# Narrow input weights first, from ScalarE's queue, and a root of a constant as ScalarE's first operation

## The chip, the core and the metric

The kernel runs on one core of a Trainium2 chip. The metric is the device time of one execution in microseconds (us). The core's engines work side by side and meet through semaphores: TensorE (PE: matmuls; PEld: the loading of their stationary operand), VectorE (DVE), ScalarE (ACT), GpSimd (POOL) and SyncE (SP), whose work here is to issue transfers. Transfers are carried by 16 DMA engines that all queues share.

## What is computed

One step of a hybrid encoder layer in float32: a root-mean-square norm of the rows `x`, one wide input projection, from which a state-space branch and a sparse-attention branch are made, their gated sum, and a mixture of experts behind it. The rows are 512 of a prompt and 8 x 16 of running streams, 640 of 1024 columns. What matters here is the head of it:

```python
def rmsnorm(x, g):
    y = x * lax.rsqrt(jnp.mean(x * x, axis=-1, keepdims=True) + EPS)
    return y * g

h = rmsnorm(x, norm_mix_g)
proj = h @ w_in                                  # 1024 x 9064
z, xbc, dt_raw, q, k, v, qi, ki, wi, g = jnp.split(proj, split_points, axis=-1)
```

Of these columns k, v, ki, wi and dt (256, 72 and 32 columns, 360 in all) are the narrow input weights, the entry `("small",)` of the kernel.

## The kernel before

The 640 rows are five tiles of 128 rows (`NT = 5`), four of the prompt and one of the streams (`SMP`). Every engine has one instruction stream, written out by hand in this order, with explicit semaphores; nothing is reordered by a scheduler. The order of loads of weights stands in `ring.order`: `("small",)` is its first entry, three transfers (`cols(K0, 256)`, `cols(KI0, 72, SKI)`, `cols(DT0, 32, SDT)`) into slot 2 of `wring`; then `("wqi",)`, one transfer of 512 columns, and then `("q", 0)` in 16 pieces. SP's function `chunks(upto_key)` issues the entries from `sent[0]` on until a key.

SP's stream at the start (L981 to L999): tile 0 of the rows into `xtm[:, 0]`, five small parameter transfers into `par`, tile 1, then `chunks(("small",))`, tiles 2 and 3, the tile of the streams, six rows of parameters (five of them spread over all partitions), then `("wqi",)` and `("q", 0)`.

For each tile ScalarE waits for its transfer (`tile_loaded`), squares the rows and sums the squares (L2086), waits for VectorE's mean plus EPS (`row_var`, L2696) and takes the root (L2088). After tile 0 it copies the turned parameters out of PSUM (L2079). VectorE takes the reciprocal, refines it in four small steps (L2682 to L2685) and scales the rows (L2700). TensorE turns the scaled tile (L1595), VectorE multiplies it by the gain into `hT` (L2707). TensorE's own stream is: turns of tile 0, turns of tile 1, kv product of tile 0 (L1622), turns of tile 2, kv product of tile 1, and so on. The first kv product waits for all three parts of `("small",)` (`slot_loaded[2]` at 48). Behind the last kv product come the products with `("wqi",)` (L1591) and the rest of the kernel, all of it in order.

ScalarE's functions work from tables that an instruction of its own loads (ACT_TABLE_LOAD); the program has one wherever the next function isn't in the loaded table.

Of the kernel before, what the change touches and what calls it, by code (L numbers as in the profile page):

```python
# [16 lines left out]
ACT = mybir.ActivationFunctionType  # L17
# [300 lines left out]
def hybrid_layer(nc, x_prompt, x_sample, cache_k, cache_v, cache_kidx, state_conv, state_ssm,  # L318
# [9 lines left out]
    ring = Ring(4)  # L328
# [35 lines left out]
    with ExitStack() as ctx:  # L364
        def sb(name, shape, dtype=F32):
            return ctx.enter_context(nc.sbuf_tensor(name, shape, dtype))

        def sem(name):
            return ctx.enter_context(nc.semaphore(name))
# [5 lines left out]
        ones = sb("ones", [P, P])  # L375
# [174 lines left out]
        nothing = ssq[:, 5, 7:8]  # L550
# [14 lines left out]
        slot_loaded = [sem(f"slot_loaded{i}") for i in range(4)]  # L565
# [3 lines left out]
        dve_chain, pool_chain = sem("dve_chain"), sem("pool_chain")  # L569
# [18 lines left out]
        def wait_full(eng, key):  # L588

            b, n, _, _ = banks.job[key]  # L590
            eng.wait_ge(full[b], n)

        def release(ins, key):

            ins.then_inc(free[banks.job[key][0]], 1)

        def wait_read(eng, key, short=0):

            b, _, _, n = banks.job[key]
            eng.wait_ge(free[b], n - short)  # L600

        def slot(key):
            s = ring.job[key][0]
            if key == ("wso", 1, 0):
                return oTf[:, 0:4096].rearrange("p (k n) -> p k n", k=KD)
            if key in SUMMED:
                return wflat[:, 4096 * s:4096 * s + 2048].rearrange("p (k n) -> p k n", k=KD)
            return wring[:, s, :, :] if s < 3 else hTf[:, 0:4096].rearrange("p (k n) -> p k n", k=KD)
# [345 lines left out]
        def _(sp):  # L954
            def chunks(upto_key):

                while sent[0] < len(ring.order):
                    key, user, parts = ring.order[sent[0]]
                    if user:
                        wait_full(sp, user)  # L960
                    for part, src in parts:
                        sp.dma_start(part(slot(key)), src).then_inc(slot_loaded[ring.job[key][0]], 16)
                    sent[0] += 1
                    if key == upto_key:
                        return
# [12 lines left out]
                sp.dma_start(dst, a_rows[tt, HG * g:HG * (g + 1), :].rearrange("(o i h) l -> o i (h l)", o=1, i=2)  # L978
                             .broadcast_to([P, 2, 512])).then_inc(decays_loaded[decays_load(g, tt)[0]], 16)

            sent = [0]  # L981
            sp.dma_start(xtm[:, 0, :], x_prompt[0, 0:P, :]).then_inc(tile_loaded[0], 16)
            for lo, hi, i, src in ((0, 96, 0, conv_w.rearrange("w (c p) -> (w c) p", p=P)),
                                   (96, 120, 0, conv_b.rearrange("(c p) -> c p", p=P)),
# [3 lines left out]
                sp.dma_start(par[lo:hi, i, :], src).then_inc(params_loaded, 16)  # L988
            for tt in range(1, SMP):
                sp.dma_start(xtm[:, tt, :], x_prompt[0, tt * P:(tt + 1) * P, :]).then_inc(tile_loaded[tt], 16)  # L990
                if tt == 1:
                    chunks(("small",))
            sp.dma_start(xtm[:, SMP, :], x_sample.rearrange("b q d -> (b q) d")).then_inc(tile_loaded[SMP], 16)
            for dst, src in ((a_row[:], A_log), (dtb_row[:], dt_bias), (dsk_row[:], D_skip),
                             (brow[:, 0:MG], b_router_group), (brow[:, MG:MG + NE], b_router_expert)):
# [105 lines left out]
            for tt in range(NT):  # L1101
                src = x_prompt[0, tt * P:(tt + 1) * P, :] if tt < SMP else x_sample.rearrange("b q d -> (b q) d")
# [970 lines left out]
        def _(act):  # L2073
            fn = nc.scalar.activation

            def copy(key, out, in_):

                wait_full(act, key)
                release(fn(out, in_, ACT.Copy), key)  # L2079


            for tt in range(NT):
                act.wait_ge(tile_loaded[tt], 16)
# [1023 lines left out]
```

## Time and profile before

| what | us |
|---|---|
| median of three runs | 1440.05 |
| lowest and highest run | 1435.79, 1441.82 |
| the profiled execution, span from its first to its last instruction | 1436.9 |
| TensorE busy in the span | 1313.0 (91%) |
| VectorE, ScalarE, POOL busy | 850.7, 506.8, 234.7 |

The page gives no time of the profiled execution but its span. A row of a timeline has the start and the duration of an instruction, or of like ones merged (x2), in us from the span's start, and in brackets how long the engine had stood idle and what ended that. A transfer appears twice: the issue on its queue (SPq), and the landing, counted from the issue's start.

### The profile page before, as it was taken

How to read it: one execution, taken by the hardware profiler on the slowest of the kernel's cores; microseconds unless marked ns; L12 is line 12 of the kernel's file. 1: busy time of each engine (PE TensorE's matmuls, PEld its weight loads, DVE VectorE, ACT ScalarE, POOL GpSimd, SP SyncE). 2: the span in 40 equal slices, each digit the busy share in tenths (PEclk: the TensorE clock that was granted, in tenths of full speed). 3: DMA queues.
4: the chain of work that ended last, by engine and by line, in shares of the span. 5: the costliest groups of instructions: out<-in, count | busy, mean ns of one | idle time of the engine just before them, and what ended most of it. 6: DMA issues, size and time to landing. Idle time of an engine off the chain costs nothing. (4 is left out here: it accounts for less than half of the span.)

```text
span 1436.9 us, 19590 instructions
## 1 busy us (share of the span) xinstructions
PE 1313.0 (91%) x7122; PEld 883.9 (62%) x7122; DVE 850.7 (59%) x1794; ACT 506.8 (35%) x1187; POOL 234.7 (16%) x334
## 2 busy tenths in 40 slices
PE   7999999899999999999989999999999889878770
PEld 5565667667676676776567776677755545544440
DVE  4248888689899898898855743743324522211105
ACT  2144133764654755634756521100011211111112
POOL 2000000230330330321640000000000033222210
PEclk9999999999999999998999999999999889998995
DMA  8413326336335435343039629032055489999965
GB/s 272 133 30 59 96 99 177 100 91 189 122 98 173 131 112 145 113 143 101 2 79 200 201 70 230 1 117 87 31 188 223 178 346 413 415 416 415 414 255 224
DMA packets 148691, 247.48 MB, mean 172 GB/s; under 512 B 40052, under 2 KB 107364, under 8 KB 139668
## 3 DMA queue, kind: packets, MB, share of 16 engines
q1 hardware_dynamic: 137524, 215.10, 44.9%
q0 software_dynamic: 11072, 31.12, 6.2%
q8 instruction: 58, 0.95, 0.3%
q14 instruction: 37, 0.30, 0.1%
HBM read 216.50 MB, written 36.88 MB: 176 GB/s over the span
## 5 line engine op out<-in xcount | busy, mean ns | idle before, releaser
L713 PE MATMUL psum<-hT,wring 128*128 128x320 f32 x1024 | 288.8, 435 | 2.6 <-ACT wring L689 2.2
L713 PEld LDWEIGHTS psum<-hT,wring 128*128 128x128 f32 x1024 | 192.8, 190 | 85.2 <-ACT wring L689 4.3
L713 PE MATMUL psum<-wring 128*128 128x320 f32 x768 | 217.4, 433 | 0.0
L713 PEld LDWEIGHTS psum<-wring 128*128 128x128 f32 x768 | 145.8, 190 | 61.3 <-ACT wring L689 0.9
L1595 PE MATMUL psum<-ident,arena 128*128 128x128 f32 (+3 forms) x950 | 137.8, 285 | 25.6 <-ACT arena L2079 7.5
L1595 PEld LDWEIGHTS psum<-ident,arena 128*128 128x128 f32 (+3 forms) x950 | 105.8, 143 | 77.8 <-issue 56.8
L689 ACT ACTIVATE wring<-psum 128x320 f32<-128x320 f32 (+2 forms) x140 | 50.1, 381 | 173.9 <-PE psum L713 173.3
L2955 DVE TENSOR_TENSOR arena<-psum,arena 128x128 f32<-128x128 f32 x32 | 9.3, 292 | 152.6 <-ACT arena L2242 152.6
L2079 ACT ACTIVATE arena<-psum 128x512 f32<-128x512 f32 (+8 forms) x155 | 72.3, 520 | 75.1 <-PE psum L1595 48.7
L689 ACT ACTIVATE arena<-psum 128x320 f32<-128x320 f32 x48 | 21.0, 438 | 193.5 <-PE psum L779 158.4
L1843 PE MATMUL psum<-wring,arena 128*64 128x256 f32 x512 | 64.3, 407 | 17.1 <-issue 14.9
L2276 DVE SCALAR_TENSOR_TENSOR arena<-arena,pc 128x664 f32<-128x664 f32 x72 | 74.2, 1031 | 2.6
L1283 POOL DMA_DIRECT2D x_rows<-arena x5 | 2.7, 548 | 401.8 <-ACT arena L2235 401.8
L2763 DVE MAX8 ssq<-arena 128x8 f32<-128x1040 f32 (+3 forms) x80 | 66.5, 831 | 1.7
L2242 ACT ACTIVATE arena<-psum 128x128 f32<-128x128 f32 x32 | 8.9, 278 | 164.5 <-PE psum L1843 154.7
L2766 DVE MATCH_REPLACE8 arena<-ssq,arena 128x1040 f32<-128x1040 f32 (+3 forms) x80 | 65.2, 815 | 0.0
L1843 PEld LDWEIGHTS psum<-wring,arena 128*64 128x64 f32 x512 | 41.7, 147 | 35.8 <-issue 20.5
L779 PE MATMUL psum<-arena,wring 128*128 128x320 f32 x212 | 61.7, 432 | 0.0
L1306 POOL DMA_INDIRECT y_rows<-arena,slot_row x32 | 32.4, 1014 | 175.2 <-ACT arena L2250 151.3
L1278 POOL TENSOR_TENSOR arena<-arena 128x128 f32<-128x128 f32 (+3 forms) x64 | 44.3, 721 | 55.2 <-DVE arena L2492 55.2
L1859 PE MATMUL psum<-arena 128*64 128x512 f32 x216 | 51.3, 593 | 0.4 <-ACT arena L2244 0.4
L779 PEld LDWEIGHTS psum<-arena,wring 128*128 128x128 f32 x212 | 39.9, 189 | 17.4 <-issue 0.8
(396 smaller groups left out, 2155.4 us busy)
## 6 DMA issues: line engine op xcount, KB each, us to landing
wring<-in_w SPq DMA_DIRECT2D x32, 1024.0 KB
arena<-in_w SPq DMA_DIRECT2D x54, 512.0 KB
wring<-in_w_in SPq DMA_DIRECT2D x25, 1024.0 KB, 5.4
oT<-in_w SPq DMA_DIRECT2D x12, 1024.0 KB
arena<-a_rows SPq DMA_DIRECT2D x20, 512.0 KB, 3.9
hT<-in_w SPq DMA_DIRECT2D x10, 1024.0 KB
arena<-in_w SPq DMA_DIRECT2D x10, 1024.0 KB
arena<-in_state_ssm SPq DMA_DIRECT2D x16, 512.0 KB, 7.4
```

Source lines behind the costliest of these rows:

```text
L689: ins = nc.scalar.activation(v, bank(key + (n,))[:, a:b], ACT.Copy)
L713: ins = nc.tensor.matmul(o[:, 0:TH], wt[:, k, :], rows[:, k, :], start=n in (1, 5, 2) and k == 0, stop=k == 3, skip_group_check=True)
L779: ins = nc.tensor.matmul(o[:, 0:TH], wt[:, k, :], rows, start=n in (1, 5, 2) and k == 0 and c == 0, stop=k == 3 and c == len(chunks_of(key ...
L1278: nc.gpsimd.tensor_tensor(sm[:, u % SMS, 0:w], sm[:, u % SMS, 0:w], rinv[:, u % SMS:u % SMS + 1].broadcast_to([P, w]), ALU.mult).then_inc( ...
L1306: pool.indirect_dma_start(y_rows[:, :], bass.IndirectOffsetOnAxis(ap=slot_row[:, e:e + 1], axis=0), ysl[e % RS], None, bounds_check=4 * T ...
L1595: return nc.tensor.transpose(out, in_, ident[0:rows, 0:rows])
L1843: ins = mm(pbank(2 + e % 2)[h * SLOTS:(h + 1) * SLOTS, 0:FF].rearrange("p (c f) -> p c f", c=2), hgT[:, e % 2, k, :], w13[e % XS][:, :, k, ...
L1859: ins = mm(pbank(4 + e % 2)[m * SLOTS:(m + 1) * SLOTS, :], heT[:, e % 2, k, :], w2s[e % XS][k][:, HD2 * m:HD2 * (m + 1)], start=k == 0, st ...
L2079: release(fn(out, in_, ACT.Copy), key)
L2276: ins = stt(out=a, in0=r[:, w:w + 664], scalar=cw_col[:, w, ct:ct + 1], in1=a, op0=ALU.mult, op1=ALU.add)
L2763: link(nc.vector.max(top8, scores))
L2766: link(nc.vector.match_replace(scores, top8, scores, TAKEN))
```

## The change

SP no longer issues `("small",)`: its list starts at the second entry (`sent = [1]`), and the call behind tile 1 is gone. ScalarE issues the three parts, as the first thing in its stream, onto its own queue and with the same semaphore. Between the first part and the second it waits until POOL has written `ones` (`pool_chain` at 2) and takes the square root of one column of it into `nothing`, a column that no one reads before it is written again.

```diff
--- before.py
+++ after.py
@@ -978,7 +978,7 @@
                 sp.dma_start(dst, a_rows[tt, HG * g:HG * (g + 1), :].rearrange("(o i h) l -> o i (h l)", o=1, i=2)
                              .broadcast_to([P, 2, 512])).then_inc(decays_loaded[decays_load(g, tt)[0]], 16)
 
-            sent = [0]
+            sent = [1]
             sp.dma_start(xtm[:, 0, :], x_prompt[0, 0:P, :]).then_inc(tile_loaded[0], 16)
             for lo, hi, i, src in ((0, 96, 0, conv_w.rearrange("w (c p) -> (w c) p", p=P)),
                                    (96, 120, 0, conv_b.rearrange("(c p) -> c p", p=P)),
@@ -988,8 +988,6 @@
                 sp.dma_start(par[lo:hi, i, :], src).then_inc(params_loaded, 16)
             for tt in range(1, SMP):
                 sp.dma_start(xtm[:, tt, :], x_prompt[0, tt * P:(tt + 1) * P, :]).then_inc(tile_loaded[tt], 16)
-                if tt == 1:
-                    chunks(("small",))
             sp.dma_start(xtm[:, SMP, :], x_sample.rearrange("b q d -> (b q) d")).then_inc(tile_loaded[SMP], 16)
             for dst, src in ((a_row[:], A_log), (dtb_row[:], dt_bias), (dsk_row[:], D_skip),
                              (brow[:, 0:MG], b_router_group), (brow[:, MG:MG + NE], b_router_expert)):
@@ -2078,6 +2076,11 @@
                 wait_full(act, key)
                 release(fn(out, in_, ACT.Copy), key)
 
+            for i, (part, src) in enumerate(ring.order[0][2]):
+                act.dma_start(part(slot(("small",))), src).then_inc(slot_loaded[2], 16)
+                if i == 0:
+                    act.wait_ge(pool_chain, 2)
+                    fn(nothing, ones[:, 0:1], ACT.Sqrt)
 
             for tt in range(NT):
                 act.wait_ge(tile_loaded[tt], 16)
```

ScalarE, the head of its stream, before; `ssq` holds the sums of squares and the roots, `pc` the turned parameters, and the names in brackets are semaphores:

```order
L2086 ACT_TABLE_LOAD
L2086 ACTIVATE arena,ssq<-arena 128x1024 [waits tile_loaded0]
L2088 ACT_TABLE_LOAD
L2088 ACTIVATE ssq<-ssq 128x1 [waits row_var]
L2079 ACTIVATE pc<-psum 128x128 [waits full0]
```

The same place with the change, where line numbers are 3 higher or 2 lower than before:

```order
L2080 DMA wring<-in_w_in 128x8x256
L2083 ACT_TABLE_LOAD
L2083 ACTIVATE ssq<-ones 128x1 [waits pool_chain]
L2080 DMA wring<-in_w_in 128x8x72
L2080 DMA wring<-in_w_in 128x8x32
L2089 ACTIVATE arena,ssq<-arena 128x1024 [waits tile_loaded0]
L2091 ACTIVATE ssq<-ssq 128x1 [waits row_var]
L2077 ACTIVATE pc<-psum 128x128 [waits full0]
```

Three issues and one root stand ahead of the first square now, and one of the two table loads is gone.

SP's queue from the last of the small parameters on, before:

```order
L988 DMA arena<-in_norm_moe_g 8x128
L990 DMA arena<-in_x_prompt 128x1024
L962 DMA wring<-in_w_in 128x8x256
L962 DMA wring<-in_w_in 128x8x72
L962 DMA wring<-in_w_in 128x8x32
L990 DMA arena<-in_x_prompt 128x1024 x2
L993 DMA arena<-in_x_sample 128x1024
```

And with the change:

```order
L988 DMA arena<-in_norm_moe_g 8x128
L990 DMA arena<-in_x_prompt 128x1024 x3
L991 DMA arena<-in_x_sample 128x1024
L994 DMA a_row<-in_A_log 128x32
```

The tiles stand together there, with no weights between them; everything behind follows directly.

## Rows read from the trace of the kernel before

**Rows 1.** The page's first line: the span.

```profile
span 1436.9 us, 19590 instructions
```

**Rows 2.** Timeline, start to 40 us: start, duration, engine, line, operation, [idle before <-releaser].

```profile
0.80 1.28 ACT L2086 ACT_TABLE_LOAD   x1 [0.80 <-PEq L3096]
...
1.49 0.20 POOL L1154 MEMSET ones<- 128x128 f32 x1
...
4.72 1.06 ACT L2086 ACTIVATE arena<-arena 128x1024 f32<-128x1024 f32 x1 [2.63 <-DMA arena<-in_x_prompt]
...
5.89 1.28 ACT L2088 ACT_TABLE_LOAD   x1
7.18 0.20 ACT L2088 ACTIVATE ssq<-ssq 128x1 f32<-128x1 f32 x1
...
7.52 1.06 ACT L2086 ACTIVATE arena<-arena 128x1024 f32<-128x1024 f32 x1
...
10.45 0.75 DVE L2700 TENSOR_SCALAR arena<-arena,ssq 128x1024 f32<-128x1024 f32 x1
...
15.95 0.75 DVE L2700 TENSOR_SCALAR arena<-arena,ssq 128x1024 f32<-128x1024 f32 x1
```

**Rows 3.** The same timeline, TensorE: turns of tile 1, then kv products.

```profile
11.25 1.57 PEld L1595 LDWEIGHTS psum<-ident,arena 128*128 128x128 f32 x8 [0.49 <-DVE arena L2700]
...
12.81 0.55 PEld L1622 LDWEIGHTS psum<-wring,hT 128*128 128x128 f32 x2
...
13.02 6.08 PE L1622 MATMUL psum<-wring,hT 128*128 128x360 f32 x16
...
19.81 5.01 PE L1622 MATMUL psum<-wring,hT 128*128 128x360 f32 x16
```

**Rows 4.** Busy time by stretch: PE, PEld, DVE, ACT, POOL, clock, DMA share, GB/s.

```profile
40.00:57.00 17.00, 17.00 (x42) 7.79 (x41) 8.03 (x12) 3.18 (x5) 1.60 (x3) 1.00 0.82 232
```

**Rows 5.** Timeline of SP's queue in narrow windows: start and duration of single issues.

```profile
0.81 0.41 SPq L982 DMA_DIRECT2D arena<-in_x_prompt  x1
...
3.25 0.36 SPq L990 DMA_DIRECT2D arena<-in_x_prompt  x1
...
3.65 0.43 SPq L962 DMA_DIRECT2D wring<-in_w_in  x1
...
4.13 0.58 SPq L962 DMA_DIRECT2D wring<-in_w_in  x1
...
4.75 2.67 SPq L962 DMA_DIRECT2D wring<-in_w_in  x1
...
7.45 2.64 SPq L990 DMA_DIRECT2D arena<-in_x_prompt  x1
```

**Rows 6.** DMA issues, same windows: KB, us to landing; tiles 0 and 1, weights 1 and 3.

```profile
arena<-in_x_prompt SPq DMA_DIRECT2D x1, 512.0 KB, 3.9
...
arena<-in_x_prompt SPq DMA_DIRECT2D x1, 512.0 KB, 4.1
...
wring<-in_w_in SPq DMA_DIRECT2D x1, 1024.0 KB, 6.7
...
wring<-in_w_in SPq DMA_DIRECT2D x1, 128.0 KB, 7.1
```

**Rows 7.** DMA packets: 7.2 to 8.2 (weights), 11.6 to 13.9 (tiles), 42.5 to 44.8 (two queues).

```profile
DMA packets 372, 0.38 MB, mean 381 GB/s; under 512 B 0, under 2 KB 372, under 8 KB 372
...
DMA packets 236, 0.87 MB, mean 378 GB/s; under 512 B 24, under 2 KB 24, under 8 KB 236
...
q1 hardware_dynamic: 16, 1.05, 144.6%
q0 software_dynamic: 16, 0.03, 4.5%
```

**Rows 8.** Busy time by stretch, columns as in rows 4; the next to last is DMA's share.

```profile
4.50:5.50 1.00, 0.00 (x0) 0.00 (x0) 0.00 (x0) 0.78 (x1) 0.79 (x3) 1.00 0.55 161
...
16.00:19.00 3.00, 3.00 (x12) 1.83 (x11) 2.60 (x8) 1.00 (x2) 0.00 (x0) 1.00 0.07 9
```

## The prediction

> **What bounds the kernel now.** I read the page's first line for the span [rows 1], then the timeline of the first 45 us, because everything that the diff touches lies there, then the issues of SP's queue one by one and their landings, and last the packets of each queue. The profiled execution's span is 1436.9 us; the page gives no other time for it, so the sum below is made against this span. The three runs shown are 1435.79, 1440.05 and 1441.82 us, so that execution lies 3.2 under the median, and I carry a difference in the start over to the median as it is.
>
> The start is a chain. The first row tile (`xtm[:, 0]`) is issued by SP at 0.81 and lands 3.9 later, at 4.71 [rows 5, 6]; ScalarE, idle until then, starts its square at 4.72, loads a second table from 5.89 for 1.28, and only then takes the root [rows 2]. The second tile's square starts at 7.52 [rows 2], just behind that tile's landing at 3.25 + 4.1 = 7.35 [rows 5, 6] and two small copies. VectorE scales tile 1 from 10.45 for 0.75 [rows 2], TensorE turns it from 11.25 for 1.57, that is until 12.82, and at 12.81 the first weight load of the kv product of tile 0 stands directly behind [rows 3]. The narrow weights (`("small",)`) had landed by 4.75 + 7.1 = 11.85 [rows 5, 6], so they had 1.0 us to spare.
>
> From 12.81 on TensorE is what everything hangs on: kv products of 6.08, of 5.01 and so on follow one another with only turns between [rows 3], and from 40 to 57 us TensorE is busy for 17.00 of 17.00 [rows 4]. VectorE has scaled tile 2 by 15.95 + 0.75 = 16.7, and TensorE is at the first kv product until 13.02 + 6.08 = 19.1 [rows 2, 3]: tiles 2 and later are early enough already. So one number decides: **when the kv product of tile 0 can start**. All later work waits on semaphores behind it, none on a clock, so a shift there is taken to move the end by as much.
>
> **The change part by part.**
>
> *The root first.* The order shows one table load ahead of the square instead of one ahead of the square and one ahead of the root. That the square runs under the root's table without a load is in the trace: the second tile's square at 7.52 follows the root with no load between [rows 2]. Removed from tile 0's path: the load, 1.28. Added: one root on 128x1, 0.20 by the row of the other root [rows 2], and the load at the head; both fall into ScalarE's idle time between 0.80 + 1.28 = 2.08 and 4.72. Its wait is for `ones`, written by POOL at 1.49 + 0.20 = 1.69 [rows 2], so it is over early. Behind that wait on ScalarE stand two DMA issues and then the square of tile 0, for which VectorE and TensorE wait.
>
> *Three issues on ScalarE.* On SP they took 0.43, 0.58 and 2.67 [rows 5]. On ScalarE, starting at 0.80, with load and root (1.28 + 0.20) counted in full between them, they end at 0.80 + 0.43 + 1.48 + 0.58 + 2.67 = 5.96; if the load runs beside the issues and the third is as quick as the second, at about 2.7. The square of tile 0 so starts between its tile's landing (below, 5.05) and 5.96, instead of 4.72. Against the 1.28 saved that leaves tile 0 earlier by nearly 1 us or by nothing. I take the middle; it decides little, because tile 1 comes next on that path, and it hangs on its own landing at 7.35.
>
> *Three issues taken from SP.* The 3.7 us of them and the 2.64 that the issue of tile 2 then stood [rows 5] are gone, so tiles 2, 3 and the sample tile are issued some 4 to 6 us earlier. By the 19.1 above this buys nothing: they were early enough. What it changes is that those three tiles now ask for the DMA engines at the same time as the narrow weights.
>
> *What the weights meet on the DMA engines.* Here the sum lies. The engines were already full: while the first weights or the tiles flow, rows show 381 and 378 GB/s at 1 KB and 4 KB a packet [rows 7]. A tile of 512 KB is so 1.39 us of all engines; the first weight part (1024 KB) 2.75; the other two parts landed 11.85 - 10.35 = 1.50 after the first [rows 5, 6]. Together, five tiles and the weights are 6.95 + 2.75 + 1.50 = 11.2 us of data. Tile 0 shows what lies around the data: it landed 3.9 after issue, 1.39 of it data, 2.51 not. If no gap is left, the last of all this lands at 0.81 + 2.51 + 11.2 = 14.5.
>
> Who is last depends on how two queues share an engine. The trace has one place where POOL's queue and SP's run together: from 42.5 to 44.8 us, 16 packets of one and 16 of the other, though 0.03 MB stand against 1.05 [rows 7]. So they take turns by packets, whatever the size. By the shapes a tile is 128 packets of 4 KB, 8 for each of 16 engines, 40 for five; each part of the weights is 1024 packets (1 KB, 288 B, 128 B), 64 for each engine, 192 in all. Taking turns, the five tiles are through when 40-odd of the 192 are, and the weights come last: at 14.5 instead of 11.85. Their spare time was 1.0, so the kv product starts at 14.5 instead of 12.81, **1.7 later**. Tile 0 gets 8 weight packets of 2.75/64 = 0.043 between its own, lands 0.34 later, at 5.05, and tile 1 likewise at 7.7; turns of tile 1 end near 13.0, before the weights.
>
> The Trainium skill, "DMA: Bandwidth & Descriptors", section "Queues, rings and completion order", says that each engine goes round the queue rows that have work and changes at a packet's end; the 16 against 16 of [rows 7] agree. The section "Issuing engines are not separate DMA queues" speaks against the change: issuing from a second engine saves issue time alone. By that the sum is what I have, with no gain in bandwidth from the second queue.
>
> Below, the bound is a start with nothing lost: the square of tile 1 at 7.35 instead of 7.52 is 0.17, and the first kv product, 6.08 against 5.01 for the next, could lose its extra 1.07 if TensorE is busy earlier: together -1.2. Above, the bounds are the last two rivals. The forecast is **+1.7: 1440.05 + 1.7 = 1441.7** (1438.6 in the profiled execution's own terms).
>
> **The rivals.**
>
> 1. *The weights get their share by bytes, or ahead of the tiles.* Tile 1 then stays the bound, and the time is 1.2 less at best, 1438.8. For it: in the hole from 4.5 to 5.5 us the engines are busy for 0.55 [rows 8], and the early weights fill it. Against it: the 16 to 16 of [rows 7].
>
> 2. *An issue on one queue holds back the other's.* SP's issue of tile 2 stood 2.64 behind the weights on its own queue [rows 5]; if what held it is shared by the queues, SP's issue of tile 1 at 3.25 waits for ScalarE's third until 5.96. Tile 1 lands 2.7 later, at 10.06, its square starts there instead of at 7.52, and the kv product 2.5 later: 1442.6. The Trainium skill, "Perfetto Trace Analysis", section "DMA Instruction — HWDGE (DVE, Sync)", describes the descriptor generator as shared and locked by one issuer at a time; no row of this trace shows two such issuers at once.
>
> 3. *ScalarE stands behind its own third issue.* If that issue ends only when the first part has drained, which the turns delay to about 14.5 - 1.5 - 0.7 = 12.3, the square of tile 0 starts 7.6 late; less 1.28 this is 6.3, and tile 1 follows: 1446.3. For it: the 2.67 of the third issue and the 2.64 behind it. Against it: on SP the third issue was over at 7.42, 2.9 before the first part landed [rows 5, 6].
>
> 4. *The weights starve, the other side.* With 192 packets against 40, they could go on losing turns to what SP sends next, the six parameter rows and the 2048 KB of `("wqi",)`: 2.1 MB at 378 GB/s is 5.5 more, and about 0.8 for the first packets behind it. They would land near 20.8, and the kv product would start 8.0 late: 1448.0. It decides from a start 7.2 late on. Against it: from 16 to 19 us, when those parameter rows passed, the engines were busy for only 0.07 [rows 8], and in such a hole the rest of the weights, 2 us or so, goes through.
>
> That the change doesn't do what it says is ruled out for the table by the order, and for the queue too.
>
> **How the numbers follow.** Forecast 0.45; rival 1 0.22; rival 2 0.15; rival 3 0.11; rival 4 0.07. The range runs from rival 1 to rival 3, 1438.8 to 1446.3, with 1 to 2 us at either end for the spread of the runs: 1437 to 1447. Measurement of this kernel can tell about 0.5%, 7.2 us, from no change. Only rival 4 is past it: slower 0.07. Faster needs 7.2 us that the start doesn't have, 0.02 for what I don't see; same 0.91.
>
> **What would show it.** In the profile after: one table load at the head of ScalarE's timeline and none before the root of tile 0; the third weight part landing behind 13, and TensorE idle between the turns of tile 1 and the first kv product (forecast); no such idle time and a start at 12.7 or before (rival 1); SP's issue of tile 1 later than 3.25 or longer than 0.36 (rival 2); a square of tile 0 after 6 though the tile has landed (rival 3); weights landing after 17 (rival 4). The forecast is wrong if kv products or what follows takes up or adds to the shift.

## The result and the profile after

The changed kernel takes 1448.98 us (median of five runs, 1446.85 to 1451.03) against 1440.05 for the kernel before, shown beside it. The ratio is 1.0062, with a 95% interval of 1.0048 to 1.0076. So it is slower by some 8.9 us, outside the range of the prediction. The profiled execution of the changed kernel is 10.5 us longer than the one of [rows 1]:

```profile
span 1447.4 us, 19590 instructions
```

The time is lost in the first 30 us. ScalarE's timeline of the changed kernel (columns as in [rows 2]):

```profile
0.80 0.46 ACTq L2080 DMA_DIRECT2D wring<-in_w_in  x1
1.29 1.28 ACT L2083 ACT_TABLE_LOAD   x1 [1.29 <-PEq L3099]
1.72 3.42 ACTq L2080 DMA_DIRECT2D wring<-in_w_in  x2
2.58 0.20 ACT L2083 ACTIVATE ssq<-ones 128x1 f32<-128x1 f32 x1
5.18 1.06 ACT L2089 ACTIVATE arena<-arena 128x1024 f32<-128x1024 f32 x1 [2.40 <-DMA arena<-in_x_prompt]
...
6.55 0.20 ACT L2091 ACTIVATE ssq<-ssq 128x1 f32<-128x1 f32 x1 [0.22 <-DVE ssq L2699]
...
10.09 1.06 ACT L2089 ACTIVATE arena<-arena 128x1024 f32<-128x1024 f32 x1 [1.14 <-DMA arena<-in_x_prompt]
```

The aim of the root is met: one table load stands at the head, none between the square of tile 0 and its root, and that root comes at 6.55 instead of 7.18 [rows 2]. The square of tile 0 starts at 5.18, just behind the issues (1.72 + 3.42 = 5.14). Then the gain is gone: the square of tile 1 starts at 10.09 instead of 7.52, and the bracket names its transfer.

TensorE in the same stretch, weight loads first, then products (as [rows 3]):

```profile
13.47 1.57 PEld L1593 LDWEIGHTS psum<-ident,arena 128*128 128x128 f32 x8 [3.26 <-DVE arena L2703]
20.86 0.50 PEld L1620 LDWEIGHTS psum<-wring,hT 128*128 128x128 f32 x2 [5.83 <-DMA wring<-in_w_in]
...
20.87 7.57 PE L1620 MATMUL psum<-wring,hT 128*128 128x360 f32 x16 [5.42 <-DMA wring<-in_w_in]
...
29.15 5.01 PE L1620 MATMUL psum<-wring,hT 128*128 128x360 f32 x16
```

The weight loads of tile 1's turns end at 15.04. They then stand still for 5.8 us, and the matmuls for 5.4, until the narrow weights are there, and the first kv product starts at 20.87 instead of 13.02: 7.85 late. It also takes 7.57 instead of 6.08. Its length adds 1.49, and the second kv product is 9.34 late (29.15 against 19.81).

When the transfers land (DMA issues in narrow windows, as [rows 6]: KB, us from issue to landing): the three parts, issued at 0.80, 1.72 and 2.17, and tile 1, issued at 3.62:

```profile
wring<-in_w_in ACTq DMA_DIRECT2D x1, 1024.0 KB, 7.8
...
wring<-in_w_in ACTq DMA_DIRECT2D x1, 288.0 KB, 12.9
...
wring<-in_w_in ACTq DMA_DIRECT2D x1, 128.0 KB, 18.7
...
arena<-in_x_prompt SPq DMA_DIRECT2D x1, 512.0 KB, 6.4
```

The smallest part is the last by far: it lands at 2.17 + 18.7 = 20.87. Tile 1 lands at 10.02 instead of 7.35.

Packets by queue (packets, MB, share of the 16 engines), q1 being SP's queue and q10 ScalarE's; a pair from 8 to 12.5 us, one from 13.5 to 18, one from 18.5 to 20.5:

```profile
q1 hardware_dynamic: 445, 1.63, 92.7%
q10 hardware_dynamic: 443, 0.12, 12.1%
...
q1 hardware_dynamic: 801, 0.43, 30.9%
q10 hardware_dynamic: 742, 0.10, 15.0%
...
q1 hardware_dynamic: 397, 0.80, 102.5%
q10 hardware_dynamic: 79, 0.01, 3.1%
```

This is the larger part of the loss in six rows. While SP sends tiles, the two queues move 445 and 443 packets: one each in turn, but 1.63 MB against 0.12. From 13.5 to 18 SP sends mainly the rows of parameters, and the turns stay nearly even, 801 to 742. ScalarE's 742 packets are 46 for each engine in 4.5 us, one in 0.097 us on average. The third part lands 6.25 after the second (20.87 against 1.72 + 12.9 = 14.62). By then some 400 of its 1024 packets have passed: the trace has 2487 of ScalarE's queue up to 14.62, of which the first two parts are 2048. Its last 79 take the two microseconds from 18.5 on, beside 397 of SP's, mostly of `("wqi",)`; on how many engines they lie is not shown. In the middle stretch the engines are not even full (columns as in [rows 4]):

```profile
13.50:18.00 4.50, 1.94 (x8) 1.54 (x8) 3.98 (x12) 1.29 (x4) 0.00 (x0) 1.00 0.46 117
```

They are busy for 0.46 of it and move 117 GB/s, against the 381 and 378 of [rows 7]. The weights wait all the same. What makes the turns slow shows in SP's queue alone, from 16 to 19 us in the kernel before (the hole of [rows 8]), and in both queues from 14 to 15 us in the changed kernel:

```profile
q1 hardware_dynamic: 349, 0.03, 7.1%
...
q10 hardware_dynamic: 114, 0.01, 12.2%
q1 hardware_dynamic: 115, 0.01, 7.1%
```

The rows of parameters are slow by themselves: with nothing of the weights beside them they pass at 349 packets in 3 us, 116 in one. In the changed kernel they pass at 115, and ScalarE's queue, one for one, at 114.

From there on the shift is carried. The first long product behind the early stages and the first product of a late one, in the kernel before (timeline of TensorE):

```profile
205.09 5.17 PE L713 MATMUL psum<-hT,wring 128*128 128x320 f32 x16
...
1056.13 6.17 PE L1746 MATMUL psum<-wring,arena 128*128 128x512 f32 x14
```

and the same two in the changed kernel:

```profile
214.51 5.80 PE L713 MATMUL psum<-hT,wring 128*128 128x320 f32 x16
...
1064.89 5.31 PE L1744 MATMUL psum<-wring,arena 128*128 128x512 f32 x12
```

They are 9.42 and 8.76 late, so in these two executions nothing between makes up for it.

### The profile page after: what moved, and what is told of

Same layout as the page of the kernel before. It is cut to its first block and busy times, and to the rows that moved or that the text cites. A ratio compares the mean times of both kernels' runs of the same rounds, so it can differ in the third digit from the quotient of the medians.

```text
span 1447.4 us, 19590 instructions
## 1 busy us (share of the span) xinstructions
PE 1315.0 (91%) x7122; PEld 886.8 (61%) x7122; DVE 850.5 (59%) x1794; ACT 505.4 (35%) x1187; POOL 234.1 (16%) x334
## 5 line engine op out<-in xcount | busy, mean ns | idle before, releaser
L1841 PE MATMUL psum<-wring,arena 128*64 128x256 f32 x512 | 70.3, 436 | 20.0 <-issue 18.2
L1841 PEld LDWEIGHTS psum<-wring,arena 128*64 128x64 f32 x512 | 45.3, 157 | 41.1 <-issue 25.4
```

What stands on the lines that cost most here:

```text
L1841: ins = mm(pbank(2 + e % 2)[h * SLOTS:(h + 1) * SLOTS, 0:FF].rearrange("p (c f) -> p c f", c=2), hgT[:, e % 2, k, :], w13[e % XS][:, :, k, ...
```

## The experiments

All ratios are to the kernel before, run on the same chip beside the experiment, with a 95% interval.

**The root alone.** To the kernel before, only this is added:

```diff
+            act.wait_ge(pool_chain, 2)
+            fn(nothing, ones[:, 0:1], ACT.Sqrt)
             for tt in range(NT):
                 act.wait_ge(tile_loaded[tt], 16)
```

> The kernel before with the root of the constant alone; the weights stay on SP's queue. If the cost of the change lies in the queue: the second table load (1.28) leaves tile 0's path, its root comes at about 6.1 instead of 7.18, but tile 1's square can move only from 7.52 to its tile's landing at 7.35; the first kv product then starts near 12.65 instead of 12.81, and the time stays within 0.1% of before (ratio 0.998 to 1.001). If the root itself costs (its wait, or the table): a ratio near the changed kernel's 1.006, and a first kv product well behind 13.

Measured: 1441.04 us, ratio 1.0009 (0.9998 to 1.0021). One table load; the square of tile 1 at 7.48. TensorE's timeline:

```profile
12.62 6.69 PE L1622 MATMUL psum<-wring,hT 128*128 128x360 f32 x16
...
20.02 5.01 PE L1622 MATMUL psum<-wring,hT 128*128 128x360 f32 x16
```

The first kv product starts 0.40 earlier, but takes 6.69 instead of 6.08 [rows 3], and the second starts 0.21 later than before. Removing a table load of 1.28 gains nothing.

**The queue alone.** The changed kernel without the wait and the root:

```diff
             for i, (part, src) in enumerate(ring.order[0][2]):
                 act.dma_start(part(slot(("small",))), src).then_inc(slot_loaded[2], 16)
-                if i == 0:
-                    act.wait_ge(pool_chain, 2)
-                    fn(nothing, ones[:, 0:1], ACT.Sqrt)
```

> The changed kernel without the root: the weights on ScalarE's queue, two table loads as before. If the queue is the cause: the third part of the weights lands near 20.5 again, the first kv product starts at 20.5 to 21.2, and the ratio to before is 1.005 to 1.008. If the root's wait on ScalarE delays the second and third part and that is the cause: weights landing before 15 and a ratio under 1.003.

Measured: 1450.44 us, ratio 1.0080 (1.0063 to 1.0097). ScalarE's timeline:

```profile
0.80 4.97 ACTq L2080 DMA_DIRECT2D wring<-in_w_in  x3
5.80 1.28 ACT L2086 ACT_TABLE_LOAD   x1 [5.80 <-issue]
7.09 1.06 ACT L2086 ACTIVATE arena<-arena 128x1024 f32<-128x1024 f32 x1
...
8.26 1.28 ACT L2088 ACT_TABLE_LOAD   x1
```

The issues hold ScalarE until 5.77; only then comes the table load. The third part lands 20.7 after its issue at 1.92, and the first kv product starts at 22.70, later still than the 20.5 to 21.2 expected. So the loss belongs to the queue.

**Holding back what follows the tiles.** In the changed kernel SP waits for the narrow weights before it issues the rows of parameters, `("wqi",)` and `("q", 0)`:

```diff
             sp.dma_start(xtm[:, SMP, :], x_sample.rearrange("b q d -> (b q) d")).then_inc(tile_loaded[SMP], 16)
+            sp.wait_ge(slot_loaded[2], 48)
             for dst, src in ((a_row[:], A_log), (dtb_row[:], dt_bias), (dsk_row[:], D_skip),
```

> The changed kernel, with SP waiting for the weights before it issues the parameter rows, wqi and q 0; the five tiles still go against the weights. If the weights lose turns, packet by packet, to what SP sends behind the tiles: they land near 14.6 instead of 20.8, the first kv product starts near 15.1, where the turns of tile 1 end, 2.3 behind before; ratio 1.001 to 1.003. If the weights are slow by themselves on ScalarE's queue (their 128-byte pieces): they land behind 18 all the same, and the ratio stays above 1.004.

Measured: 1443.02 us, ratio 1.0015 (1.0005 to 1.0024). The third part and the first kv product:

```profile
wring<-in_w_in ACTq DMA_DIRECT2D x1, 128.0 KB, 12.5
```

```profile
14.98 0.55 PEld L1621 LDWEIGHTS psum<-wring,hT 128*128 128x128 f32 x2
...
15.19 6.88 PE L1621 MATMUL psum<-wring,hT 128*128 128x360 f32 x16
```

The weights land at 2.17 + 12.5 = 14.67 instead of 20.87. One wait on SP takes back 6.2 us of landing and, by the ratios (1.0015 against 1.0062), some three quarters of the loss. This shows that what SP sends behind the tiles starved the weights. ScalarE's queue from 13 to 14 us, when the tiles are nearly through and SP waits:

```profile
q10 hardware_dynamic: 1084, 0.16, 92.3%
```

It moves 1084 packets in one microsecond, against the 114 beside the rows. The product now waits for the turns of tile 1.

**Holding back the tiles too.** The same wait, but ahead of tile 2:

```diff
             for tt in range(1, SMP):
+                if tt == 2:
+                    sp.wait_ge(slot_loaded[2], 48)
                 sp.dma_start(xtm[:, tt, :], x_prompt[0, tt * P:(tt + 1) * P, :]).then_inc(tile_loaded[tt], 16)
```

> As the run with SP waiting, but the wait stands ahead of tile 2 already, so that only tiles 0 and 1 and the parameters go against the weights. Turns by packets: the weights land near 9.5. If the second cost of the change is that SP's issue of tile 1 gets its packets only once ScalarE's third issue is over (about 5.1), tile 1 still lands near 10 and the first kv product still starts near 15; ratio 1.001 to 1.003. If tile 1 was late only because it shared the engines with tiles 2 and 3, it lands near 8 here and the first kv product starts near 13.

Measured: 1442.60 us, ratio 1.0020 (1.0008 to 1.0031). The weights land at 2.17 + 8.8 = 10.97, later than the 9.5 expected but earlier than before the change, and the first kv product starts only at 14.66. Tile 1 lands at 3.54 + 6.0 = 9.54, though nothing of SP's is behind it: tiles 2 and 3 are not what delays it.

**Which transfer makes tile 1 late.** In the changed kernel only one part stays on ScalarE's queue; the other two go on SP's queue behind tile 1. First part one stays, then part three (there `parts[2]` is issued first, and `[:2]` follow on SP's queue):

```diff
+                if tt == 1:
+                    for part, src in ring.order[0][2][1:]:
+                        sp.dma_start(part(slot(("small",))), src).then_inc(slot_loaded[2], 16)
...
+            parts = ring.order[0][2]
+            act.dma_start(parts[0][0](slot(("small",))), parts[0][1]).then_inc(slot_loaded[2], 16)
+            act.wait_ge(pool_chain, 2)
+            fn(nothing, ones[:, 0:1], ACT.Sqrt)
```

> The changed kernel with only the first part of the weights (1024 KB) on ScalarE's queue; the second and third part go on SP's queue behind tile 1, where the kernel before had them. If ScalarE's second and third issue hold back the packets of what SP issues meanwhile: tile 1, which landed 6.4 after its issue in the changed kernel and 4.1 before, lands within 5 again, near 8.0 to 8.5, the weights land by 12, and the first kv product starts near 13.2; ratio 0.999 to 1.001. If tile 1 was late because it shares the engines with 1 MB of weights: it lands behind 9.4 again, and the first kv product starts at 14.3 or later; ratio about 1.002.

> The changed kernel, but only the third part (128 KB in 1024 pieces of 128 B) goes first on ScalarE's queue; parts one and two (1024 and 288 KB) go on SP's queue behind tile 1. With part one alone on ScalarE's queue, tile 1 landed at 9.37 instead of 7.35. Theory A, sharing of the engines: part one's 1 MB, 2.75 us of all engines, lay on the engines ahead of and between the packets of the parameters and of tile 1. Part three is an eighth of that, so tile 1 lands by 8.0, and the first kv product starts near 13.0; ratio near 1.0005. Theory B, the number of pieces: making 1024 descriptors for ScalarE's part holds back those of SP's next transfers. Part three has as many, so the parameters start to flow after 4 and tile 1 lands near 9.4 again, and the first kv product starts near 14.5; ratio near 1.002.

Measured with part one: 1443.28 us, ratio 1.0021 (1.0010 to 1.0032). Tile 1 was issued at 3.37, with no issue on ScalarE near it, and landed 6.0 later, at 9.37: the issue of part three doesn't hold it. Packets from 4.2 to 6.4 us:

```profile
q10 hardware_dynamic: 702, 0.72, 94.3%
q1 hardware_dynamic: 181, 0.07, 12.0%
```

Part one has the engines nearly to itself while SP's small parameters pass, and tile 1 comes behind them. Measured with part three: 1438.93 us, ratio 0.9991 (0.9979 to 1.0003). Tile 1's landing and square:

```profile
arena<-in_x_prompt SPq DMA_DIRECT2D x1, 512.0 KB, 4.5
```

```profile
7.77 1.06 ACT L2091 ACTIVATE arena<-arena 128x1024 f32<-128x1024 f32 x1 [0.47 <-DMA arena<-in_x_prompt]
```

It lands at 3.25 + 4.5 = 7.75, as theory A says. Part three is as many pieces as part one, so the number of pieces is not what delays tile 1; part one's megabyte ahead of it is. Why SP got only 181 packets against 702 there, when the turns were even later, is not shown. The changed kernel has the same: 172 of SP's against 697 of ScalarE's from 4.2 to 6.4 us.

**Tile 1 ahead of the parameters.** The kernel before with the root first, and tile 1 issued directly behind tile 0:

```diff
             sp.dma_start(xtm[:, 0, :], x_prompt[0, 0:P, :]).then_inc(tile_loaded[0], 16)
+            sp.dma_start(xtm[:, 1, :], x_prompt[0, P:2 * P, :]).then_inc(tile_loaded[1], 16)
...
-            for tt in range(1, SMP):
+            chunks(("small",))
+            for tt in range(2, SMP):
```

> One queue, SP's, with the root of the constant first and tile 1 issued directly behind tile 0, ahead of the parameters; the weights stay behind the parameters. Tile 1 lands near 6.0 instead of 7.35, its turns end near 11.5, the weights land near 11.9 as before, and the first kv product starts near 12.1 instead of 12.81. If an earlier start of the kv products is worth its microseconds: ratio 0.9985 to 0.9995. If the first kv product only grows by what it starts earlier, as with the root alone (6.69 instead of 6.08): the second kv product starts at 19.6 to 20.0 again, ratio 1.000.

Measured: 1440.37 us, ratio 1.0006 (0.9996 to 1.0016). The parameters land later, their copies on ScalarE move from 6.48 (root alone) to 7.87, and the square of tile 1 stands behind them at 8.18, later than the 7.52 of [rows 2]. The first kv product starts at 13.32. The expectation fell: the order on ScalarE ties tile 1 to the parameters.

**What makes the first kv product long.** TensorE turns the identity into a bank that no one reads, in three versions: in the kernel before (20, 14 and 4 turns), in the changed kernel (34, 4, 20, and 46 ahead of the first kv product), and in the kernel before with the root first (20, 11, 12).

```diff
+            def idle_turns(n):
+                for _ in range(n):
+                    turn(pbank(7)[:, 0:P], ident[:])
             pe.wait_ge(S["ident_ready"], 1)
+            idle_turns(20)
             pe.wait_ge(params_loaded, 16 * 5)
...
+            idle_turns(14)
             for step in range(NT + 1):
                 if step < NT:
+                    if step == 1:
+                        idle_turns(4)
```

> The kernel before with 38 more turns of the identity on TensorE, into a free bank, ahead of the first real ones, so that TensorE works from about 1.6 us on; nothing else changes. If the first kv product is long because TensorE had stood idle ahead of it: its first matmuls take 466 ns like the later ones and not 808, it takes 5.0 to 5.3 instead of 6.08, the turns of tile 1 are shorter too, and the second kv product starts near 18.2 instead of 19.81; ratio 0.998 to 0.9995. If its length has another cause (its operands, the weights' landing): 6.1 again, second kv product at 19.8 or later, ratio 1.000 to 1.001.

> The changed kernel with TensorE kept busy up to its first kv product by turns of the identity whose result no one reads (34 ahead of the parameters, 4 ahead of tile 0, 20 ahead of tile 1, 46 behind tile 1). Theory: of the 9 us that the change costs, a part is the first kv product itself, 7.57 us instead of 6.08, because TensorE stood idle for 5.4 us before it. Then the product starts at 20.9 as in the changed kernel, takes 5.1, the next starts near 26.5 instead of 29.15, and the ratio is near 1.0044. Rival: the product is long because its operands or the memory are busy with the transfers that still run then; it stays at 7.5, the next starts near 29, and the ratio stays near 1.0062.

> The kernel before with the root of ones as ScalarE's first function and with TensorE kept busy by turns of the identity (20 ahead of the parameters, 11 ahead of tile 0, 12 ahead of tile 1); the weights stay on SP's queue. Theory: the root alone gained nothing, as its 0.4 us earlier start was given back by a longer first kv product; with TensorE busy the product takes 5.1 and starts where the weights land, 11.9, so that the next starts near 17.8 (18.41 with the busy TensorE alone, 19.81 before) and the ratio is near 0.9985. Rival: the end doesn't hang on this start so closely, and the ratio is 0.999 to 1.000.

Measured: 1437.73 us, ratio 0.9988 (0.9975 to 1.0001); 1450.35 us, ratio 1.0066 (1.0049 to 1.0084); 1437.90 us, ratio 0.9984 (0.9976 to 0.9993). The first kv product of the first:

```profile
12.62 5.08 PE L1631 MATMUL psum<-wring,hT 128*128 128x360 f32 x16 [0.20 <-DVE hT L2716]
```

of the second, with its second kv product:

```profile
21.02 5.11 PE L1631 MATMUL psum<-wring,hT 128*128 128x360 f32 x16 [1.63 <-DMA wring<-in_w_in]
...
26.84 5.01 PE L1631 MATMUL psum<-wring,hT 128*128 128x360 f32 x16
```

and of the third, with its second kv product:

```profile
12.30 5.08 PE L1631 MATMUL psum<-wring,hT 128*128 128x360 f32 x16 [0.19 <-DVE hT L2717]
...
18.50 5.11 PE L1631 MATMUL psum<-wring,hT 128*128 128x360 f32 x16
```

With TensorE busy ahead of it the product takes 5.1 in all three, whether it starts at 12.3 or at 21.0 with transfers running beside it. Its 6.08, 6.69 and 7.57 come from how little TensorE had to do ahead of it, and the rival of a busy memory falls. The length of the idle time right ahead does not decide alone: in the run with the queue alone the product takes 6.92 after 7.1 us. In the second version the second kv product is 2.31 earlier than in the changed kernel, yet the ratio shows no gain: the 1.0044 expected lies just below its interval, and the 1.0062 of the changed kernel inside it. Part of the gain is given back later, as the last section shows. The third version starts the product at 12.30 and not at 11.9, as the bracket has it waiting for VectorE's copy of the last turns (`hT`). It has the lowest ratio, and an interval wholly below 1: 0.7 to 2.4 parts in a thousand faster than the kernel before.

## Why the prediction was wrong

It forecast 1441.7, and the kernel takes 1448.98. Rival 4, at 0.07, came true, almost to its price: weights near 20.8, the kv product 8.0 late and 1448.0, against 20.87, 7.85 and 1448.98. Its direction was right, and the closeness of the price in part luck: it counted the rows and all of `("wqi",)` at full rate ahead of the weights, while the engines were busy for 0.46 from 13.5 to 18 and `("wqi",)` landed at 24.3 only. Of the 7.3 that the forecast missed, 6.15 is the later start of the first kv product (7.85 against 1.7) and 1.49 its length; the sum, 7.6, is for two single executions.

- **What bounds the start: right.** The start of the first kv product decides, and its shift goes on: 9.34 at the second, 9.42 at 205 us, 8.76 at 1056, 8.9 at the end by the medians.
- **The root: right, and worth nothing at the end.** One table load is gone and tile 1 comes next on that path, at 7.48 in the run with the root alone.
- **Three issues on ScalarE: right.** They end at 5.14, between the bounds of 2.7 and 5.96.
- **Turns by packets: right from 8 us on,** by the 445 against 443. From 4.2 to 6.4 us the counts are 172 against 697, and whether SP's queue had packets ready there is not shown. The 16 against 16 of [rows 7], one packet for each engine and queue, was thin ground for it.
- **The sum behind it: the step that failed.** It counted the weights' turns against the 40 packets of the tiles and then let the rest through at full rate: "in such a hole the rest of the weights, 2 us or so, goes through". The hole of [rows 8] is one of engine time, and what it shows is how slowly the rows pass: 116 packets in a microsecond. A queue that gets one packet for each of the other's finds no hole there: the weights got 114 beside the rows from 14 to 15 us, against 1084 without them. Where nothing follows the tiles, the sum holds: 14.5 forecast, 14.67 in the run that holds back the rows, `("wqi",)` and `("q", 0)`. What each of the three costs by itself was not tried.
- **Tile 1 at 7.7: wrong, without effect here.** It landed at 10.02, near the 10.06 of rival 2, but not for rival 2's reason: its issue is later than 3.25, as that rival's sign has it, but stands at 3.62 and not at 5.96, and with neither part two nor part three on ScalarE's queue it still lands at 9.37. It would have cost 2.2 even without the starved weights (15.19 against 13.02 in the run with the rows held back).
- **The length of the first kv product: not in the sum.** The prediction named only its excess of 1.07 as a possible gain. It grew by 1.49 instead, behind matmuls that had stood idle for 5.4.

The Trainium skill, "DMA: Bandwidth & Descriptors", section "Queues, rings and completion order", has the engines go round the rows that have work; the trace agrees from 8 us on, at 445 to 443 and 801 to 742, and the 172 to 697 before that are not explained. By its section "Issuing engines are not separate DMA queues" a second issuer saves issue time alone, and the trace agrees in that no bandwidth was won (117 GB/s from 13.5 to 18 us); the ratio of 1.0062 adds what a second queue can lose.

## What to carry to other kernels

Before a load moves to a queue of its own, count its packets for each engine and everything that the other queue will send until they are through, not only what is sent beside its start: many small packets against large or slow ones get the small share (0.12 MB against 1.63 here, and 114 packets in a microsecond against 1084 alone). Before the change the order of issue on SP's queue kept the weights ahead of tile 2 (landed by 11.85, and tile 2 at 7.45 + 5.9 = 13.35), and that is what the change gave up. Price the length of the first product behind a wait as well, by how much TensorE will have had to do ahead of it.

## What the runs showed of the hardware

The length of a matmul behind an idle time, one kv product each, in the changed kernel and in the kernel before (minimum, median and maximum in ns, one line of the code):

```profile
L1620 PE MATMUL psum<-wring,hT x16: 466/642/968, 20.9 to 28.0; 128*128 128x360 f32 x16
```

```profile
L1622 PE MATMUL psum<-wring,hT x16: 466/466/808, 13.0 to 18.6; 128*128 128x360 f32 x16
```

After 5.4 us of idle time most matmuls are long, the longest some twice the 466; in the kernel before most are at 466 already. The column of the granted clock reads 1.00, the level of 2.4 GHz, over both products, so here only the durations tell.

The gain of a busy TensorE can be lost again far behind. The first 6 us of the product at 205 us, in the kernel before, in the version with TensorE busy, in the changed kernel with TensorE busy, and in the version with root and busy TensorE (columns as in [rows 4], the granted clock third from the end):

```profile
205.00:211.00 6.00, 6.00 (x21) 4.17 (x21) 5.79 (x14) 3.29 (x8) 0.00 (x0) 0.89 0.01 3
```

```profile
203.50:209.50 6.00, 6.00 (x16) 4.05 (x16) 5.57 (x13) 2.05 (x5) 0.00 (x0) 0.68 0.00 0
```

```profile
212.00:218.00 6.00, 6.00 (x17) 3.86 (x16) 5.76 (x13) 2.04 (x5) 0.00 (x0) 0.66 0.00 0
```

```profile
203.30:209.30 6.00, 6.00 (x21) 4.25 (x21) 5.79 (x14) 3.35 (x8) 0.00 (x0) 0.90 0.00 0
```

The granted clock there is 0.89, 0.68, 0.66 and 0.90, means of stretches at both levels; TensorE had been busy for 8.44 of the 10 us before in each. The first sixteen matmuls there, in the kernel before with TensorE busy (timeline):

```profile
203.58 6.42 PE L713 MATMUL psum<-hT,wring 128*128 128x320 f32 x16
```

At 0.68 they take 6.42 instead of the 5.17 of before, which is most of the 1.4 that the busy TensorE had won at the second kv product (18.41 against 19.81). Why it was 0.90 in the last of the four is not shown. The same sixteen take 5.80 in the changed kernel and 6.43 in its version with TensorE busy, whose lead there falls from 2.24 (212.27 against 214.51) to 1.6. At the first product of the late stage that version is 1.09 behind (1065.98 against 1064.89), so the rest is lost between; where is not shown. A gain of one or two microseconds at the start is so at the limit of what these runs can tell.
